# Prompt attention of a hybrid decoder layer: masks added by TensorE, and value products in two column halves

## The chip, the cores and the metric

The kernel runs on one core of a Trainium2 chip. The time is the device time of one execution in microseconds. The kernel before took 2649.48 us, the median of three runs (2646.3, 2649.48 and 2649.58).

## The reference, cut to what matters

One inference step of one layer for a prompt of 1024 tokens and for 64 sampled tokens. The change touches only the attention of the prompt. Each of 8 query heads (2 key/value heads `g`, 4 query heads `j` for each) has three branches: over 63 compressed keys, over all earlier keys (the top 16 blocks of 64 are all there are in a prompt of 1024), and over a sliding window of 512 keys.

```
def _masked_softmax(s, mask):
    s = where(mask, s, NEG_INF)
    p = where(mask, exp(s - max(s)), 0)
    return p / sum(p)

compressed: mask = blk_end <= q_pos
selected:   mask = valid & (kpos <= pos)
window:     mask = (rel >= 0) & (rel < WINDOW)
o = softmax(q k^T * SCALE, mask) @ v              # for each branch, 64 columns of v
out = g0 * o_cmp + g1 * o_slc + g2 * o_win
```

All of it is fp32. Everything else of the layer (projections, the S5 branch, the attention of the sampled tokens, merge, FFN) is as it was.

## The kernel before, in words

The program is a row of phases, each a block with one instruction stream for each engine: projections, S5, compression, attention of the sampled tokens, `phase_prompt` (968 to 1333 us of the profiled execution), a GLU product, merge, output product and the two FFN products. Between two phases the engines meet at a barrier.

`phase_prompt` works through 192 units in a fixed order written out by `prompt_units`: for each `j` of 4, for each tile `i` of 128 query tokens of 8, for each `g` of 2, the branches CMP (63 keys), SLC (`i`+1 tiles of 128 keys) and WIND (`min(i, 4)`+1 tiles). So a unit with small `i` is short, and one with `i` = 7 has 8 and 5 tiles. For each unit:

- `score` on TensorE (PE): queries times keys, in float32r with the keys split in a high and a low part (`k_hi` L2198, `k_lo` L2199; `c_hi` L2192, `c_lo` L2193 for CMP). The queries are the weights (128 columns), the keys stream past, up to 512 columns for one instruction. The two products of a piece accumulate in PSUM.
- `maximum` on VectorE (DVE): adds the causal mask to the last 128 scores (L2321), in WIND with `i` >= 4 also `behind_win` to the first 128 (L2323), in CMP `cmp_mask` to all 63 (L2319); then the negated row maximum (L2325).
- `exponentials` on ScalarE (ACT): exp with the sum of the row (L2286).
- `transpose` on PE: each 128x128 tile of probabilities (L2213, CMP L2210) into one of two PSUM buffers, which `take` copies to `pT`, DVE the even groups of up to four tiles and ACT the odd ones.
- `values` on PE: each transposed tile as weights (128 columns) times 64 columns of v in fp32, summed over the tiles (L2226; CMP, with 63 rows, L2223). The trace has two records for each fp32 product.
- after six units DVE weighs the three results by gate and row sum (L2343 to L2349), and after each `j` eight transposes bring the outputs into feature order.

PE's order is `transpose(u)`, then the scores of units that may start (up to 4 ahead, as 5 PSUM banks allow: `score_plan`), then `values(u - 1)`. The other phases also use narrower weights: L1836 (the values of the sampled tokens) multiplies four quarters of 32 weight columns, each with its own 32 PSUM rows, and L1803/L1804 two halves of 64.

SP loads the masks and then brings `hT` back from DRAM for the phases behind. GpSimd (POOL) prepares `c_hi`, `c_lo` and the later pieces of `k_hi`, `k_lo`, `qs`.

Of the kernel before, what the change touches and what calls it, by code (L numbers as in the profile page):

```python
# [8 lines left out]
F32R = mybir.dt.float32r  # L9
# [7 lines left out]
P = 128  # L17
# [2054 lines left out]
def phase_prompt(nc, d, r):  # L2072
# [8 lines left out]
    with ExitStack() as ctx:  # L2081
# [4 lines left out]
        causal = sb("causal", [P, P])  # L2086
        behind_win = sb("behind_win", [P, P])
        cmp_mask = sb("cmp_mask", [P, TT, NC_P])
# [29 lines left out]
        @block.sync  # L2118
        def _(sp):
            for dst, name in ((causal, "causal"), (behind_win, "behind_win"), (any_cmp, "any_cmp")):  # L2120
                sp.dma_start(dst[:], d[name]).then_inc(m_ld, 16)
            sp.dma_start(cmp_mask[:], d["cmp_mask"]).then_inc(m_ld, 16)
            sp.dma_start(r["hT"][:, :, 0:TOK], d["hT_kept"]).then_inc(h_ld, 16)
            sp.wait_ge(h_ld, 16)
# [47 lines left out]
        def _(pe):  # L2172
# [11 lines left out]
            def score(u):  # L2184
# [5 lines left out]
                if br == CMP:  # L2190
                    s = s_ps[:, 512 * s_at[u]:512 * s_at[u] + NCE]
                    pe.matmul(s, q, c_hi[:, g, :], start=True, stop=False)  # L2192
                    ins = pe.matmul(s, q, c_lo[:, g, :], start=False, stop=True)  # L2193
                else:
                    s, k0, n = scores_of(u), tiles[0] * P, len(tiles) * P
                    for at in range(0, n, 512):
                        w = min(512, n - at)
                        pe.matmul(s[:, at:at + w], q, k_hi[:, g, br - 1, k0 + at:k0 + at + w], start=True, stop=False)  # L2198
                        ins = pe.matmul(s[:, at:at + w], q, k_lo[:, g, br - 1, k0 + at:k0 + at + w], start=False, stop=True)  # L2199
# [16 lines left out]
            def values(u):  # L2216
# [7 lines left out]
                else:  # L2224
                    for m, t in enumerate(tiles):
                        ins = pe.matmul(o_ps[:, g, br, :], pT[u % 2][:, m, :], v_nat[:, t, br, own(g)],  # L2226
                                        start=(m == 0), stop=(m == len(tiles) - 1))
# [9 lines left out]

            for v in starts[0]:
                score(v)
# [33 lines left out]
        def _(act):  # L2273
            copy = lambda out, in_: act.activation(out, in_, ACT.Copy)
            cols = slice(0, PIECES[1])
            for g in range(NKV):
                copy(qs[0][own(g), g, cols], qkT[own(g), 0, cols]).then_inc(hi_set, 1)
                copy(k_hi[own(g), g, :, cols], qkT[own(g), NG:NG + 2, cols]).then_inc(hi_set, 1)
                copy(k_hi[other(g), g, :, cols], qkT[own(g), NG:NG + 2, cols]).then_inc(hi_set, 1)

# [19 lines left out]
        def _(dve):  # L2300
# [10 lines left out]
            dve.wait_ge(m_ld, 64)  # L2311

            def maximum(u):
# [4 lines left out]
                if br == CMP:  # L2318
                    link(dve.tensor_tensor(s[:, 0:n], s[:, 0:n], cmp_mask[:, i, :], ALU.add))  # L2319
                else:  # L2320
                    link.put(dve.tensor_tensor(s[:, n - P:n], s[:, n - P:n], causal[:], ALU.add))  # L2321
                    if br == WIND and i >= WT:
                        link.put(dve.tensor_tensor(s[:, 0:P], s[:, 0:P], behind_win[:], ALU.add))  # L2323
                    link.sync()
# [644 lines left out]
def constants():  # L2969
# [23 lines left out]
    out.update(causal=mask(k > q), behind_win=mask(k <= q),  # L2993
# [92 lines left out]
```

## Time and profile before

| | before |
|---|---|
| median of 3 runs | 2649.48 us |
| the profiled execution | 2647.24 us |
| its span | 2645.6 us |
| PE busy | 2379.7 us (90%), 17882 instructions |
| weight loads (PEld) busy | 2079.5 us (79%) |
| DVE busy | 1171.3 us (44%) |
| ACT busy | 796.6 us (30%) |
| POOL busy | 235.9 us (9%) |
| mean granted clock of TensorE | 0.922 of 2.4 GHz |

"Busy" is the share of time in which an engine has an instruction under way; a PE record includes the time that a product takes to pass through the array, so records overlap, and the distance from start to start tells how fast they go. Full clock (1.00 in the rows) is 2.4 GHz, 0.50 is 1.2 GHz. Between 968 and 1331 us of the span lies the phase of the change. A row of busy time by stretch gives start:end, its length, then for PE, PEld, DVE, ACT and POOL the busy us with the number of instructions, then the granted clock, the DMA engines' busy share and GB/s. In rows 6 the stretches are, to the whole microsecond, the query tiles `i` = 3 of the first `j`, `i` = 0 to 3 of the third and `i` = 2 of the fourth.

### The profile page before, as it was taken

How to read it: one execution, taken by the hardware profiler on the slowest of the kernel's cores; microseconds unless marked ns; L12 is line 12 of the kernel's file. 1: busy time of each engine (PE TensorE's matmuls, PEld its weight loads, DVE VectorE, ACT ScalarE, POOL GpSimd, SP SyncE). 2: the span in 40 equal slices, each digit the busy share in tenths (PEclk: the TensorE clock that was granted, in tenths of full speed). 3: DMA queues.
4: the chain of work that ended last, by engine and by line, in shares of the span. 5: the costliest groups of instructions: out<-in, count | busy, mean ns of one | idle time of the engine just before them, and what ended most of it. 6: DMA issues, size and time to landing. Idle time of an engine off the chain costs nothing. (4 is left out here: it accounts for less than half of the span.)

```text
span 2645.6 us, 44711 instructions
## 1 busy us (share of the span) xinstructions
PE 2379.7 (90%) x17882; PEld 2079.5 (79%) x17882; DVE 1171.3 (44%) x2127; ACT 796.6 (30%) x1513; POOL 235.9 (9%) x294
## 2 busy tenths in 40 slices
PE   7995886999968769999969999897999998999998
PEld 3553666999954458888848888686999998999998
DVE  2542862555534456777723111134121212555554
ACT  2221142444423334445421011112111112444443
POOL 0000321111011241110000000131000000000000
PEclk9997876999969967899989999898999998999999
DMA  4105301333243520000021101131211112112122
GB/s 157 67 0 163 64 1 68 130 131 135 67 173 151 235 93 1 1 1 1 1 64 25 48 24 48 67 93 60 75 47 41 46 42 89 40 48 75 48 74 75
DMA packets 133725, 183.24 MB, mean 69 GB/s; under 512 B 21952, under 2 KB 111744, under 8 KB 125088
## 3 DMA queue, kind: packets, MB, share of 16 engines
q1 hardware_dynamic: 117776, 91.91, 12.1%
q0 software_dynamic: 13664, 85.46, 8.5%
q10 hardware_dynamic: 2160, 4.14, 0.4%
q8 instruction: 86, 1.41, 0.2%
q14 instruction: 39, 0.32, 0.0%
HBM read 162.46 MB, written 23.16 MB: 70 GB/s over the span
## 5 line engine op out<-in xcount | busy, mean ns | idle before, releaser
L2956 DVE TENSOR_TENSOR f_a_lo<-aT,f_a_hi 128x1088 fp32r<-128x1088 f32 x128 | 164.0, 1290 | 99.0 <-ACT f_a_hi L2918 97.8
L1287 PE MATMUL c_h_ps<-c_xT_hi,c_w_hi 64*128 64x256 f32 (+1 forms) x1152 | 199.6, 312 | 0.9 <-ACT c_xb L1414 0.6
L1287 PE MATMUL c_h_ps<-c_xT_hi,c_w_lo 64*128 64x256 f32 (+1 forms) x1152 | 188.2, 292 | 0.0
L1287 PE MATMUL c_h_ps<-c_xT_lo,c_w_hi 64*128 64x256 f32 (+1 forms) x1152 | 188.1, 292 | 0.0
L2889 PE MATMUL f_ps<-f_a_hi,f_w_hi 128*128 128x384 f32 (+1 forms) x768 | 172.0, 332 | 10.8 <-DVE f_a_lo L2956 10.8
L2733 PE MATMUL e_ps<-e_h_hi,e_w_hi 128*128 128x384 f32 (+1 forms) x768 | 169.9, 329 | 11.6 <-DVE e_h_lo L2780 11.6
L2918 ACT ACTIVATE f_a_hi<-aT 128x1088 fp32r<-128x1088 f32 x128 | 141.8, 1112 | 118.6 <-PE f_ps L2889 118.2
L2889 PE MATMUL f_ps<-f_a_lo,f_w_hi 128*128 128x384 f32 (+1 forms) x768 | 170.2, 329 | 0.0
L2889 PE MATMUL f_ps<-f_a_hi,f_w_lo 128*128 128x384 f32 (+1 forms) x768 | 170.2, 329 | 0.0
L2733 PE MATMUL e_ps<-e_h_lo,e_w_hi 128*128 128x384 f32 (+1 forms) x768 | 169.7, 329 | 0.0
L2770 DVE TENSOR_TENSOR e_w_lo<-aT,e_w_hi 128x1024 fp32r<-128x1024 f32 x32 | 39.2, 1225 | 294.8 <-ACT e_w_hi L2743 294.8
L2733 PE MATMUL e_ps<-e_h_hi,e_w_lo 128*128 128x384 f32 (+1 forms) x768 | 169.7, 329 | 0.0
L374 PE MATMUL z_ps<-w_qkv,hs 128*128 128x512 f32 (+1 forms) x432 | 160.8, 532 | 5.9 <-DMA w_qkv<-in_w_in 5.9
L2286 ACT ACTIVATE pr_prob<-pr_s_ps,pr_nmax 128x63 f32<-128x63 f32 (+6 forms) x192 | 109.6, 571 | 169.5 <-DVE pr_nmax L2325 167.8
L2226 PE MATMUL pr_o_ps<-kept,pr_pT 128*128 128x64 f32 x1056 | 155.6, 296 | 1.1 <-DVE pr_pT L2263 1.0
L1516 DVE TENSOR_TENSOR c_xT_lo<-c_t_ps,c_xT_hi 128x512 fp32r<-128x512 f32 (+1 forms) x144 | 93.1, 647 | 142.1 <-ACT c_xT_hi L1407 138.8
L2446 PE MATMUL m_ps<-m_h_hi,m_w_hi 128*128 128x384 f32 (+1 forms) x384 | 134.1, 349 | 19.8 <-DVE m_h_lo L2495 19.8
L2226 PEld LDWEIGHTS pr_o_ps<-kept,pr_pT 128*128 128x128 f32 x1056 | 145.8, 212 | 5.0 <-DVE pr_pT L2263 2.4
L1287 PEld LDWEIGHTS c_h_ps<-c_xT_hi,c_w_hi 64*128 64x128 f32 x1152 | 139.4, 201 | 10.2 <-issue 5.3
L374 PEld LDWEIGHTS z_ps<-w_qkv,hs 128*128 128x128 f32 x432 | 82.0, 192 | 81.9 <-issue 76.1
L2733 PEld LDWEIGHTS e_ps<-e_h_hi,e_w_hi 128*128 128x128 f32 x768 | 131.7, 188 | 12.0 <-issue 12.0
L2889 PEld LDWEIGHTS f_ps<-f_a_hi,f_w_hi 128*128 128x128 f32 x768 | 131.6, 189 | 11.1 <-issue 11.1
(476 smaller groups left out, 4965.6 us busy)
## 6 DMA issues: line engine op xcount, KB each, us to landing
aT<-in_w_ffn SPq DMA_DIRECT2D x32, 512.0 KB, 4.0
f_w<-in_w_ffn SPq DMA_DIRECT2D x32, 512.0 KB, 3.5
m_w_g<-in_w_in SPq DMA_DIRECT2D x16, 512.0 KB, 5.2
w_qkv<-in_w_in SPq DMA_DIRECT2D x8, 652.0 KB, 9.0
scratch_x<-o_x POOLq DMA_DIRECT2D x9, 512.0 KB, 4.9
hT<-scratch_x POOLq DMA_DIRECT2D x4, 1152.0 KB, 6.9
scratch_hT_kept<-hT SPq DMA_DIRECT2D x1, 4352.0 KB, 19.3
hT<-scratch_hT_kept SPq DMA_DIRECT2D x1, 4352.0 KB, 14.1
```

Of the source, the lines that this page charges most:

```text
L374: multiply = lambda b, c: pe.matmul(z_ps[:, b, 0:parts[b][1]], hs[k][:, c, :], w_qkv[:, c, parts[b][0]:sum(parts[b])], start=(c == 0), sto ...
L1287: ins = pe.matmul(h_ps[:, h, 0:n], w1_parts[wp][rows, v, 2 * c + l + CS * half, :], xT[c % RING][xp][rows, l * n + half:l * n + half + n], ...
L1516: dve.tensor_tensor(columns(xT[c % RING][1], b), transposed(b, c), columns(xT[c % RING][0].bitcast(F32), b), ALU.subtract).then_inc(x_low, 1)
L2226: ins = pe.matmul(o_ps[:, g, br, :], pT[u % 2][:, m, :], v_nat[:, t, br, own(g)], start=(m == 0), stop=(m == len(tiles) - 1))
L2286: act.activation(prob[u % AHEAD][:, 0:s.shape[1]], s, ACT.Exp, bias=nmax[:, u:u + 1], accum_out=sums[:, u:u + 1]).then_inc(exp_done, 1)
L2446: pe.matmul(ps[n % 2][:, g, 0:m], w_split[k][g][wp][:, t, :], h[hp][:, t, at:at + m], start=(t == 0 and e == 0), stop=(t == DT - 1 and e = ...
L2733: ins = pe.matmul(ps[k][:, b, 0:cols], w[k][wp][:, c, :], h[hp][:, c, at:at + cols], start=(c == 0 and m == 0), stop=(c == DT - 1 and m == 2))
L2770: dve.tensor_tensor(w[k][1][:], raw[k], w[k][0][:].bitcast(F32), ALU.subtract).then_inc(w_split, 1)
L2889: ins = pe.matmul(ps[f][:, b, 0:cols], w[m % 2][wp][:, k, f * P:(f + 1) * P], a[n % AB][ap][:, at:at + cols], start=(n == 0 and e == 0), s ...
L2918: copy = lambda out, in_: act.activation(out, in_, ACT.Copy)
L2956: dve.tensor_tensor(a_lo[n % AB][:], aT[:, KC * c + k, :], a_hi[n % AB][:].bitcast(F32), ALU.subtract).then_inc(a_split, 1)
```

## The change

Two things, both in `phase_prompt`.

The masks become one constant array (identity, causal mask, window mask, eight masks for CMP), loaded by one DMA and copied by ACT into float32r. PE adds them: a product of the identity (as weights) with the mask accumulates on the scores, right behind the products of the same piece. A piece that has a mask is 128 wide, so the scores are cut differently: where there was one piece of 512, 384 or 256 columns with the masked tile at its end, there are now two. DVE only takes the maximum.

The value products of SLC and WIND are issued in halves: for each tile of keys first weight columns 0 to 63 into PSUM rows 0 to 63, then columns 64 to 127 into rows 64 to 127. CMP's value product stays whole. A `nop` stands ahead of them.

```diff
--- before.py
+++ after.py
@@ -2083,9 +2083,8 @@
         pb = lambda name, shape: ctx.enter_context(nc.psum_tensor("pr_" + name + "_ps", shape, F32))
         sem = ctx.enter_context(Semaphores(nc, "pr_"))
         ident, qkT, v_nat, gates, kc_p, vc_p, oT, oTs = (r[n] for n in ("ident", "qkT", "v_nat", "gates", "kc_p", "vc_p", "oT", "oTs"))
-        causal = sb("causal", [P, P])
-        behind_win = sb("behind_win", [P, P])
-        cmp_mask = sb("cmp_mask", [P, TT, NC_P])
+        masks_f = sb("masks_f", [P, 3 * P + TT * NCE])
+        masks = sb("masks", [P, 3 * P + TT * NCE], F32R)
         any_cmp = sb("any_cmp", [P, 1])
         qs = [sb(f"qs{k}", [P, NKV, SEQ], F32R) for k in range(2)]
         k_hi = sb("k_hi", [P, NKV, 2, SEQ], F32R)
@@ -2117,9 +2116,9 @@
 
         @block.sync
         def _(sp):
-            for dst, name in ((causal, "causal"), (behind_win, "behind_win"), (any_cmp, "any_cmp")):
-                sp.dma_start(dst[:], d[name]).then_inc(m_ld, 16)
-            sp.dma_start(cmp_mask[:], d["cmp_mask"]).then_inc(m_ld, 16)
+            sp.dma_start(masks_f[:], d["prompt_masks"]).then_inc(m_ld, 16)
+            sp.dma_start(any_cmp[:], d["any_cmp"]).then_inc(m_ld, 16)
+            sp.wait_ge(m_ld, 32)
             sp.dma_start(r["hT"][:, :, 0:TOK], d["hT_kept"]).then_inc(h_ld, 16)
             sp.wait_ge(h_ld, 16)
 
@@ -2190,13 +2189,21 @@
                 if br == CMP:
                     s = s_ps[:, 512 * s_at[u]:512 * s_at[u] + NCE]
                     pe.matmul(s, q, c_hi[:, g, :], start=True, stop=False)
-                    ins = pe.matmul(s, q, c_lo[:, g, :], start=False, stop=True)
+                    pe.matmul(s, q, c_lo[:, g, :], start=False, stop=False)
+                    ins = pe.matmul(s, masks[:, 0:P], masks[:, 3 * P + i * NCE:3 * P + (i + 1) * NCE], start=False, stop=True)
                 else:
                     s, k0, n = scores_of(u), tiles[0] * P, len(tiles) * P
-                    for at in range(0, n, 512):
-                        w = min(512, n - at)
+                    edges = {n - P: P, **({0: 2 * P} if br == WIND and i >= WT else {})}
+                    at = 0
+                    while at < n:
+                        w = P if at in edges else min(512 - at % 512, n - P - at)
                         pe.matmul(s[:, at:at + w], q, k_hi[:, g, br - 1, k0 + at:k0 + at + w], start=True, stop=False)
-                        ins = pe.matmul(s[:, at:at + w], q, k_lo[:, g, br - 1, k0 + at:k0 + at + w], start=False, stop=True)
+                        ins = pe.matmul(s[:, at:at + w], q, k_lo[:, g, br - 1, k0 + at:k0 + at + w],
+                                        start=False, stop=at not in edges)
+                        if at in edges:
+                            ins = pe.matmul(s[:, at:at + P], masks[:, 0:P], masks[:, edges[at]:edges[at] + P],
+                                            start=False, stop=True)
+                        at += w
                 ins.then_inc(s_done, 1)
 
             def transpose(u):
@@ -2222,9 +2229,11 @@
                 if br == CMP:
                     ins = pe.matmul(o_ps[:, g, br, :], pT[u % 2][0:NC_P, 0, :], vc_p[:, own(g)], start=True, stop=True)
                 else:
+                    pe.nop(nofuse=True)
                     for m, t in enumerate(tiles):
-                        ins = pe.matmul(o_ps[:, g, br, :], pT[u % 2][:, m, :], v_nat[:, t, br, own(g)],
-                                        start=(m == 0), stop=(m == len(tiles) - 1))
+                        for rows in (own(0), own(1)):
+                            ins = pe.matmul(o_ps[rows, g, br, :], pT[u % 2][:, m, rows], v_nat[:, t, br, own(g)],
+                                            start=(m == 0), stop=(m == len(tiles) - 1))
                 ins.then_inc(pv_done, 1)
 
             def features(j):
@@ -2235,6 +2244,7 @@
                         ins = pe.transpose(pt_ps[n % 2][:, m, :], o_j[j % 2][:, 4 * k + m, :], ident[:])
                     ins.then_inc(pt_done, 1)
 
+            pe.wait_ge(masks_set, 1)
             for v in starts[0]:
                 score(v)
             for u in range(U):
@@ -2277,6 +2287,8 @@
                 copy(qs[0][own(g), g, cols], qkT[own(g), 0, cols]).then_inc(hi_set, 1)
                 copy(k_hi[own(g), g, :, cols], qkT[own(g), NG:NG + 2, cols]).then_inc(hi_set, 1)
                 copy(k_hi[other(g), g, :, cols], qkT[own(g), NG:NG + 2, cols]).then_inc(hi_set, 1)
+            act.wait_ge(m_ld, 32)
+            copy(masks[:], masks_f[:]).then_inc(masks_set, 1)
 
             def exponentials(u):
                 s = scores_of(u)
@@ -2308,20 +2320,13 @@
                 for rows in (own(g), other(g)):
                     dve.tensor_tensor(k_lo[rows, g, :, cols], qkT[own(g), NG:NG + 2, cols], k_hi[own(g), g, :, cols],
                                       ALU.subtract).then_inc(lo_set, 1)
-            dve.wait_ge(m_ld, 64)
+            dve.wait_ge(m_ld, 32)
 
             def maximum(u):
                 _, i, _, br, _ = units[u]
                 s = scores_of(u)
                 n = s.shape[1]
                 dve.wait_ge(s_done, u + 1)
-                if br == CMP:
-                    link(dve.tensor_tensor(s[:, 0:n], s[:, 0:n], cmp_mask[:, i, :], ALU.add))
-                else:
-                    link.put(dve.tensor_tensor(s[:, n - P:n], s[:, n - P:n], causal[:], ALU.add))
-                    if br == WIND and i >= WT:
-                        link.put(dve.tensor_tensor(s[:, 0:P], s[:, 0:P], behind_win[:], ALU.add))
-                    link.sync()
                 dve.tensor_reduce(nmax[:, u:u + 1], s[:, 0:n], X, ALU.max, negate=True).then_inc(max_set, 1)
 
             def coefficients(u):
@@ -2990,9 +2995,10 @@
     q, k = np.arange(P)[:, None], np.arange(P)[None, :]
     mask = lambda hidden: np.where(hidden, NEG, 0.0).astype(np.float32)
     ends = CS * np.arange(NC_P) + CL - 1
-    out.update(causal=mask(k > q), behind_win=mask(k <= q),
-               cmp_mask=mask(ends[None, None, :] > (P * np.arange(TT)[None, :] + q)[:, :, None]),
-               any_cmp=(q >= CL - 1).astype(np.float32))
+    ends = CS * np.arange(DH) + CL - 1
+    rows = [np.eye(P, dtype=np.float32), mask(k > q), mask(k <= q),
+            mask(ends[None, None, :] > (P * np.arange(TT)[None, :] + q)[:, :, None]).reshape(P, TT * DH)]
+    out.update(prompt_masks=np.concatenate(rows, 1), any_cmp=(q >= CL - 1).astype(np.float32))
     out.update(win_mask=win_mask, new_mask=new_mask)
     out.update(gsum=gsum, gspread=np.ascontiguousarray(gsum.T), in_page=(np.arange(P, dtype=np.int32) % (PAGE // CS))[:, None])
     return out
```

How that moves PE's instructions, first where the units are long. PE's order at the last query tile of the first `j` (`i` = 7), from CMP's values of one `g` on: transposes, the scores of WIND, the values of SLC, the next CMP unit. Before:

```order
 L2223 MATMUL pr_o_ps<-vc_p,pr_pT 128x64
 L2213 MATMUL pr_pt_ps<-ident,pr_prob 128x128 x5
 L2198 MATMUL pr_s_ps<-pr_k_hi,pr_qs 128x512
 L2199 MATMUL pr_s_ps<-pr_k_lo,pr_qs 128x512
 L2198 MATMUL pr_s_ps<-pr_k_hi,pr_qs 128x128
 L2199 MATMUL pr_s_ps<-pr_k_lo,pr_qs 128x128
 L2226 MATMUL pr_o_ps<-kept,pr_pT 128x64 x8
 L2210 MATMUL pr_pt_ps<-ident,pr_prob 63x128
```

and now:

```order
 L2230 MATMUL pr_o_ps<-vc_p,pr_pT 128x64
 L2220 MATMUL pr_pt_ps<-ident,pr_prob 128x128 x5
 L2200 MATMUL pr_s_ps<-pr_k_hi,pr_qs 128x128
 L2201 MATMUL pr_s_ps<-pr_k_lo,pr_qs 128x128
 L2204 MATMUL pr_s_ps<-pr_masks 128x128
 L2200 MATMUL pr_s_ps<-pr_k_hi,pr_qs 128x384
 L2201 MATMUL pr_s_ps<-pr_k_lo,pr_qs 128x384
 L2200 MATMUL pr_s_ps<-pr_k_hi,pr_qs 128x128
 L2201 MATMUL pr_s_ps<-pr_k_lo,pr_qs 128x128
 L2204 MATMUL pr_s_ps<-pr_masks 128x128
 L2235 MATMUL pr_o_ps<-kept,pr_pT 64x64 x16
 L2217 MATMUL pr_pt_ps<-ident,pr_prob 63x128
```

Four products of scores have become eight, and eight value products sixteen halves. The same at `i` = 1, where SLC and WIND have two tiles each. Before, from a transpose of CMP on:

```order
 L2210 MATMUL pr_pt_ps<-ident,pr_prob 63x128
 L2198 MATMUL pr_s_ps<-pr_k_hi,pr_qs 128x256
 L2199 MATMUL pr_s_ps<-pr_k_lo,pr_qs 128x256
 L2226 MATMUL pr_o_ps<-kept,pr_pT 128x64
 L2213 MATMUL pr_pt_ps<-ident,pr_prob 128x128
```

and now:

```order
 L2217 MATMUL pr_pt_ps<-ident,pr_prob 63x128
 L2200 MATMUL pr_s_ps<-pr_k_hi,pr_qs 128x128
 L2201 MATMUL pr_s_ps<-pr_k_lo,pr_qs 128x128
 L2200 MATMUL pr_s_ps<-pr_k_hi,pr_qs 128x128
 L2201 MATMUL pr_s_ps<-pr_k_lo,pr_qs 128x128
 L2204 MATMUL pr_s_ps<-pr_masks 128x128
 L2235 MATMUL pr_o_ps<-kept,pr_pT 64x64 x2
 L2220 MATMUL pr_pt_ps<-ident,pr_prob 128x128
```

Two score products have become five. On DVE, in the first units of the phase, the order was:

```order
 L2319 TENSOR_TENSOR pr_s_ps<-pr_s_ps,pr_cmp_mask 128x63
 L2325 TENSOR_REDUCE pr_nmax<-pr_s_ps 128x1
 L2321 TENSOR_TENSOR pr_s_ps<-pr_s_ps,pr_causal 128x128
 L2325 TENSOR_REDUCE pr_nmax<-pr_s_ps 128x1
 L2321 TENSOR_TENSOR pr_s_ps<-pr_s_ps,pr_causal 128x128
 L2325 TENSOR_REDUCE pr_nmax<-pr_s_ps 128x1
```

and is now a row of maxima alone:

```order
 L2330 TENSOR_REDUCE pr_nmax<-pr_s_ps 128x1 x4
 L2270 COPY pr_pT<-pr_pt_ps 63x128
 L2330 TENSOR_REDUCE pr_nmax<-pr_s_ps 128x1 x2
```

## Rows read from the trace of the kernel before

**Rows 1.** Busy time by stretch of the phase (start:end us, length), granted clock last

```profile
968.00:1060.00 92.00, 88.37 (x498) 79.83 (x499) 64.94 (x172) 38.65 (x120) 30.60 (x30) 0.70 0.10 40
1060.00:1150.00 90.00, 85.89 (x603) 77.25 (x602) 67.66 (x192) 43.80 (x132) 8.03 (x6) 0.91 0.01 1
```

**Rows 2.** Groups by line: busy us, mean ns, idle us before and its releaser

```profile
L2226 PE MATMUL pr_o_ps<-kept,pr_pT 128*128 128x64 f32 x1056 | 155.6, 296 | 1.1 <-DVE pr_pT L2263 1.0
...
L2321 DVE TENSOR_TENSOR pr_s_ps<-pr_s_ps,pr_causal 128x128 f32<-128x128 f32 x128 | 37.6, 294 | 22.5 <-PE pr_s_ps L2199 19.8
...
L2319 DVE TENSOR_TENSOR pr_s_ps<-pr_s_ps,pr_cmp_mask 128x63 f32<-128x63 f32 x64 | 14.4, 224 | 15.5 <-PE pr_s_ps L2193 15.5
```

**Rows 3.** Waits of 968 to 1331: engine and line, releaser: us, times, longest

```profile
ACT pr_prob L2286 <- DVE pr_nmax L2325: 167.8, 149, 3.4
...
PEld pr_o_ps L2223 <- issue: 21.1, 39, 2.9
```

**Rows 4.** Timeline of PE at full clock: start us, us to the end, instruction, count

```profile
1200.01 0.39 PE L2199 MATMUL pr_s_ps<-pr_k_lo,pr_qs 128*128 128x512 f32 x1
1200.24 0.28 PE L2198 MATMUL pr_s_ps<-pr_k_hi,pr_qs 128*128 128x256 f32 x1
1200.36 0.28 PE L2199 MATMUL pr_s_ps<-pr_k_lo,pr_qs 128*128 128x256 f32 x1
1200.57 0.43 PE L2223 MATMUL pr_o_ps<-vc_p,pr_pT 63*128 63x64 f32 x2
1200.93 0.76 PE L2213 MATMUL pr_pt_ps<-ident,pr_prob 128*128 128x128 f32 x5
...
1202.17 1.27 PE L2226 MATMUL pr_o_ps<-kept,pr_pT 128*128 128x64 f32 x10
1203.29 0.27 PE L2210 MATMUL pr_pt_ps<-ident,pr_prob 128*63 128x128 f32 x1
```

**Rows 5.** Timeline of PE in the phase of the sampled tokens: quarters and halves

```profile
871.87 0.60 PE L1817 MATMUL a_p_ps<-ident,a_s_all 128*128 128x128 f32 x4
872.39 0.65 PE L1836 MATMUL a_o_ps<-a_vx,a_pT 128*32 128x64 f32 x32
872.98 0.65 PE L1796 MATMUL a_s_ps<-a_kT,a_qs 128*64 128x256 f32 x4
...
873.49 0.20 PE L1803 MATMUL a_new_ps<-kept,a_qs 128*64 x1
873.50 0.20 PE L1804 MATMUL a_new_ps<-kept,a_qs 128*64 128x8 f32 x1
873.55 0.20 PE L1803 MATMUL a_new_ps<-kept,a_qs 128*64 x1
```

**Rows 6.** Busy time by stretch, one query tile each: j 0, j 2 and, last, j 3

```profile
1003.00:1019.00 16.00, 16.00 (x70) 14.39 (x69) 7.81 (x21) 5.60 (x15) 0.00 (x0) 0.50 0.00 1
...
1157.00:1166.00 9.00, 6.52 (x51) 5.45 (x49) 6.90 (x26) 4.05 (x16) 0.00 (x0) 1.00 0.01 3
1166.00:1176.00 10.00, 9.27 (x40) 8.63 (x41) 6.67 (x23) 4.10 (x15) 0.00 (x0) 0.52 0.00 1
1176.00:1184.00 8.00, 7.96 (x58) 6.67 (x57) 7.28 (x23) 4.53 (x16) 0.00 (x0) 0.96 0.00 0
1184.00:1193.00 9.00, 8.84 (x69) 7.88 (x68) 6.64 (x18) 3.97 (x11) 0.00 (x0) 1.00 0.01 2
...
1261.00:1272.00 11.00, 10.96 (x55) 9.25 (x55) 7.46 (x22) 4.63 (x15) 0.00 (x0) 0.65 0.00 0
```

**Rows 7.** Timeline around a wait of PE in the seventh query tile

```profile
1220.83 1.01 ACT L2286 ACTIVATE pr_prob<-pr_s_ps,pr_nmax 128x896 f32<-128x896 f32 x1 [2.43 <-DVE pr_nmax L2325]
...
1222.51 0.29 PE L2210 MATMUL pr_pt_ps<-ident,pr_prob 128*63 128x128 f32 x1 [0.35 <-issue]
```

**Rows 8.** Timeline at the phase's start

```profile
964.42 1.69 ACT L2274 ACTIVATE pr_k_hi<-kept 64x768 fp32r<-64x768 f32 x2
...
968.27 0.42 PE L2192 MATMUL pr_s_ps<-pr_c_hi,pr_qs 128*128 128x64 f32 x1 [9.75 <-POOL pr_c_lo L2139]
```

## The prediction, made before the run

> **What bounds the kernel now.** I read first the busy time by stretch over the phase of the change. There the reader is to see PE busy for 88 of 92 us and 86 of 90 us, weight loads for 80 and 77, DVE for 65 and 68, and a granted clock of 0.70 in the first stretch and 0.91 in the second [rows 1]. So PE is the bound of the phase, DVE is not far behind, and the clock is not always full. Second, the groups by line: value products are the largest, 1056 records, and the mask additions cost DVE 37.6 + 14.4 us [rows 2] and, for the 32 of the window's start at the same 0.29, 9.3: 61 us. Third, the waits: the largest is ACT's for the row maximum, 167.8 us [rows 3]. ACT is no bound, so that wait alone costs nothing; what PE itself waits for is small, 21.1 us before the values of CMP [rows 3]. Fourth, the timeline of PE, for the real pace. Ten records of value products start at 1202.17 and the next row at 1203.29: 0.112 us each, though each streams only 64 columns [rows 4]. Score products of 256 columns stand 0.12 us apart and one of 512 columns takes 0.23 us [rows 4]. Below 256 columns the pace is the same 0.112: the load of 128 weight columns sets it, not the columns that stream.
>
> The Trainium skill (TensorE: Matmul & The Clock Gate, LDWEIGHTS) has a load's time as its weight columns divided by 1.2 GHz, 107 ns for 128 columns. The trace agrees, with 112 ns. By that rule a load of 64 columns is 53 ns.
>
> **Value products in halves.** 1056 records are 528 products, 0.224 us each. After, each is four records, two for each half. The phase of the sampled tokens shows halves: the first half's record starts at 873.49, the other half's at 873.50, the first's next at 873.55 [rows 5]. The halves run beside each other, and a step of 64 weight columns takes 0.06 us. The quarters with 64 streamed columns, as here, run 32 records from 872.39 to before 872.98, eight steps of four, so a step is at most 0.07 us including what follows [rows 5]. I take 0.057. A value product is then two steps, 0.114 us, and 528 x (0.224 - 0.114) = 58 us less.
>
> Each change between whole and divided array costs. L1817's four transposes start at 871.87 and go at about 0.11, so they are issued by 872.30; the quarters start at 872.39, 0.09 later. Eight steps of 0.057 end at 872.85, and the next row stands at 872.98, another 0.13 [rows 5]. CMP's product of 63 rows shows the pair of changes within the phase: from 1200.36 to 1200.93 is 0.57 us where three records at 0.112 would take 0.34, so 0.23 [rows 4]. The first load on each side can't be hidden, about 0.03 and 0.05 more; I take 0.29 for a pair. SLC and WIND have 128 units and each is now such an island between transposes and scores: 128 x 0.29 = 37 us. The value part is worth 58 - 37 = 21 us less on PE; a unit of fewer than 2.6 tiles loses. Bounds: 0.23 for a pair gives 29 us less, and 0.35 gives 13 less.
>
> The Trainium skill (TensorEngine Tiling (Array Packing), Key Properties) says that changing the tiling mode, not just the tile, drains TensorE. It speaks against this change, and rows 4 and 5 agree with 0.09 to 0.13 us on each side.
>
> **Masks on PE.** 224 products are added (64 CMP, 128 causal, 32 of the window's start), each with its own load: 224 x 0.112 = 25 us. Cutting the pieces adds 104 pairs of high and low products (in 13 of the 16 SLC and WIND lengths, for each `g` and `j`). A pair of 256 becomes two of 128: 4 x 0.112 instead of 2 x 0.118, 0.21 more. Pairs of 384 and 512 become 256 + 128 and 384 + 128. With 0.17 for a product of 384 (between the rows for 256 and 512) that is 0.11 more. Summed over the lengths this is 14 us. PE gets 39 us more for masks, so 39 - 21 = 18 us more work in all, if the clock were always full. At the nearest bound a mask product costs only its 128 columns, half of 0.112, and the sum falls by 12.
>
> **Masks off DVE.** 61 us less busy. Where DVE or what waits for it holds PE, this counts. By query tile (both `g`, one `j`, full clock), PE's work changes by +1.4 us (`i` = 0), +1.8, +1.0, +0.5, +0.1, +0.3, -0.1 and -0.4 (`i` = 7): short units pay for islands and masks, long ones gain.
> - `i` = 4 to 7: PE is full but for waits like that of rows 7: a transpose held for 0.35 us by a buffer that ACT empties only behind an exp, which had itself waited for DVE's maximum, which stands behind the causal mask. There are about two in each query tile. With 0.3 to 0.5 us less on DVE ahead of them most go. I take 0.5 us for each tile, 2.0 for each `j`. Together with PE's work: -2.1.
> - `i` = 0 of the later `j`: 9 us with DVE busy for 6.9, loads for 5.5 [rows 6]. Here DVE is the bound. It loses 2 x (2 x 0.29 + 0.22) = 1.6, PE gains 1.4; I take -1.0.
> - `i` = 1: the clock is 0.52 and loads are busy for 8.6 of 10 us [rows 6]. PE is the bound, and at half clock its +1.8 is nearer 2.9. `i` = 2 is at 0.96 in one `j` and at 0.65 in another, 8 us and 11 [rows 6]: +1.2. `i` = 3, at full clock: +0.5.
> - the first `j` runs at 0.50 through `i` = 3, 16 us where a later `j` takes 9.5 (1184 to 1193 and a little more) [rows 6]: +0.9, +2.9, +1.4, +0.4.
>
> First `j`: 5.6 - 2.1 = +3.5. Each later one: -1.0 + 2.9 + 1.2 + 0.5 - 2.1 = +1.5, three of them +4.5. The sum is +8 us.
>
> **Start of the phase.** PE now also waits for the masks in float32r. PE's first product waits for POOL until 968.27; ACT's earlier copies end at 966.1 [rows 8]. A copy of 896 columns is about 1 us on ACT (its exp of 896 takes 1.01 [rows 7]), so it ends near 967 to 967.6 if the load is in by then: hidden, at worst 1 us. The load of `hT` now waits for the masks on SP; no one in this phase reads it, and it has 360 us.
>
> Against the profiled execution, 2647.2 us, the sum is 2655. The median of the three runs stands 2.2 us above it and one run 0.9 below, so I leave the figure at 2655.
>
> **Rivals.**
> 1. *Faster, by the clock.* Before, the clock falls behind `i` = 0, where PE is idle most, and `i` = 1 is run at 0.52 [rows 6]. With DVE lighter and PE fuller in `i` = 0 it may not fall. Then the PE work of `i` = 1, 9.27 us at 0.52, is 4.8, with 1.8 more and the pauses about 7.4 us, where the forecast has 10 + 2.9. `i` = 2 takes 8 + 1 = 9 where it takes 11 at 0.65, in two `j` of three. That is 7 us less for each later `j`, on average. If all three stay up, 2655 - 22 = 2633; one or two give 2641 to 2648. For it: the fall comes only where PE waits. Against it: the new pauses at each island add idle time of their own.
> 2. *Slower, by the clock.* The first `j` is full of work for PE from `i` = 2 on and still stays at 0.50 to the end of `i` = 3 [rows 6]. In the later ones it rises in `i` = 2, when long score products come. These are now cut to 256 + 128. If a later `j` stays low through `i` = 3 it loses about 10 us (16 for 9.5, and part of `i` = 2): 2665 for one, 2675 for two.
> 3. *Faster, by the chain through DVE.* ACT's 167.8 us of waiting [rows 3] say that the chain from scores to exp is long. If it holds PE more often than the timeline shows, and PE's masks partly hide, 10 to 15 us more are won: 2640 to 2645.
> 4. *The halves don't run beside each other.* Four steps of 0.057 are 0.228, as before, and the 58 us don't come: 2713. Rows 5 speak against it.
>
> **How the numbers follow.** My forecast 0.40; rival 1 0.25; rival 2 0.17; rival 3 0.14; rival 4 0.02; another 0.02 that the changes between array modes are nearly free, 2620. A change under 0.2%, 5.3 us, is about what can't be told from none. The forecast's own range is 2645 to 2664, a good third of it within 0.2%. From the cases: faster 0.38, same 0.19, slower 0.43. The range 2634 to 2670 leaves out the far ends of rivals 1 and 2 and the last two.
>
> **What would show it.** Value records in pairs 0.01 us apart, steps of 0.057; about 0.1 us idle on each side of a burst. Score products below 256 columns still at 0.112, mask products too. DVE about 210 us in the phase. Query tile 3 at full clock slightly longer than 9.5 us, tile 7 slightly shorter than before. The clock by query tile decides between the forecast and rivals 1 and 2. It is wrong if a burst costs much more or less than 0.29 beyond its steps, or if the clock of `i` = 1 to 3 is another.

## The result: 2619.7 us, 1.0% faster

The changed kernel takes 2619.67 us (median of 4 runs, 2617.64 to 2622.25), the kernel before on the same chip 2648.35. The ratio is 0.990, with a 95% interval of 0.9873 to 0.9927. The forecast was 2655, the range 2634 to 2670: sign and size were wrong. Executions more than 1.5% above the fastest of their kernel count as slow and are left out of the ratios (one each of e1 and e4 below, 2688.15 and 2724.58 us, which the medians and ranges there still include).

The profiled execution of the changed kernel takes 2618.84 us. The head of its page, and its counts of busy time:

```profile
span 2617.3 us, 47527 instructions
...
PE 2360.6 (90%) x19370; PEld 2062.2 (79%) x19370; DVE 1123.8 (43%) x1903; ACT 795.5 (30%) x1514; POOL 236.0 (9%) x294
```

DVE has lost 47.5 us, PE 19 although it has 1488 records more (1056 halves, 224 mask products, 208 of the cuts). From PE's first product of the phase to DVE's last weighing of results (L2348, L2343 before) there are 329.6 us where there were 362.7, 33.1 less. The span is only 28.3 shorter, as the phases ahead and behind, which the change does not touch, took 3.1 and 1.7 us more this time. Busy time by stretch (columns as in [rows 1]), first the two stretches of [rows 1], then four query tiles of the third `j`, `i` = 0 to 3:

```profile
968.00:1060.00 92.00, 86.12 (x857) 78.28 (x858) 59.87 (x125) 42.92 (x127) 34.47 (x35) 0.80 0.13 50
1060.00:1150.00 90.00, 88.57 (x1091) 80.14 (x1091) 60.46 (x150) 47.34 (x153) 12.52 (x7) 1.00 0.01 2
1145.60:1153.20 7.60, 6.84 (x62) 5.83 (x61) 5.05 (x19) 3.86 (x16) 0.00 (x0) 1.00 0.01 2
1153.20:1160.00 6.80, 6.62 (x72) 5.80 (x71) 4.91 (x16) 3.77 (x15) 0.00 (x0) 1.00 0.02 4
1160.00:1168.10 8.10, 8.10 (x94) 7.33 (x94) 5.79 (x16) 4.44 (x15) 0.00 (x0) 1.00 0.00 0
1168.10:1177.00 8.90, 8.90 (x111) 7.90 (x111) 5.78 (x16) 4.03 (x12) 0.00 (x0) 1.00 0.01 2
```

The granted clock is 1.00 in all four query tiles, where [rows 6] has 0.52 for `i` = 1 of the same `j`, and 0.96 and 0.65 for `i` = 2 of the third and the fourth. That is the first thing to see. The groups of the phase by line, as in [rows 2]:

```profile
L2330 DVE TENSOR_REDUCE pr_nmax<-pr_s_ps 128x1 f32<-128x63 f32 (+6 forms) x192 | 103.9, 543 | 59.2 <-PE pr_s_ps L2204 38.5 <-PE pr_s_ps L2193 17.5
...
L2235 PE MATMUL pr_o_ps<-kept,pr_pT 128*64 128x64 f32 x2112 | 91.6, 231 | 1.9 <-DVE pr_pT L2273 1.9
```

And its waits, as in [rows 3]:

```profile
ACT pr_prob L2298 <- DVE pr_nmax L2330: 136.0, 122, 3.6
...
PEld pr_o_ps L2230 <- issue: 3.5, 9, 0.8
```

ACT waits less for the maxima (136.0 us, before 167.8), and DVE waits more for PE: 59.2 us ahead of its maxima, mostly for the mask products (L2204, L2193), where it was 22.5 and 15.5 ahead of its mask additions [rows 2]. PE's wait before CMP's values has gone from 21.1 us to 3.5. PE's timeline at full clock, in a tile of five tiles of keys (`i` = 4):

```profile
1179.78 0.33 PE L2201 MATMUL pr_s_ps<-pr_k_lo,pr_qs 128*128 128x384 f32 x1
1179.95 0.22 PE L2200 MATMUL pr_s_ps<-pr_k_hi,pr_qs 128*128 128x128 f32 x1
1180.01 0.27 PE L2201 MATMUL pr_s_ps<-pr_k_lo,pr_qs 128*128 128x128 f32 x1
1180.12 0.28 PE L2204 MATMUL pr_s_ps<-pr_masks 128*128 128x128 f32 x1
1180.33 0.80 PE L2235 MATMUL pr_o_ps<-kept,pr_pT 128*64 128x64 f32 x20
1181.06 0.32 PE L2217 MATMUL pr_pt_ps<-ident,pr_prob 128*63 128x128 f32 x1
1181.13 0.28 PE L2191 MATMUL pr_s_ps<-pr_c_hi,pr_qs 128*128 128x64 f32 x1
```

From the mask product to the transpose are 0.94 us; between them lie the values of five tiles, twenty half records. Before, the ten whole records took 1.12 [rows 4] and the step into them 0.11 as any other: 1.23. The island saves 0.29 us in a unit of five tiles. By the prediction's figures it would be 5 x 0.11 - 0.29 = 0.26.

### Query tile by query tile

The time from one of DVE's weighings (L2348; L2343 before) to the next is the time of a query tile. Worked out that way from each trace, in us, with the granted clock where it is not 1.00:

| | before `j` 0 | after `j` 0 | before `j` 2 | after `j` 2 |
|---|---|---|---|---|
| `i` 0 | 12.00 @0.50 | 14.50 @0.50 | 8.03 | 7.56 |
| `i` 1 | 10.14 @0.50 | 11.56 @0.50 | 9.97 @0.52 | 6.86 |
| `i` 2 | 13.11 @0.50 | 12.03 @0.78 | 7.92 @0.96 | 8.09 |
| `i` 3 | 16.12 @0.50 | 9.92 @0.89 | 9.55 | 8.84 |
| `i` 4 | 12.51 @0.87 | 11.13 | 11.65 | 11.10 |
| `i` 5 | 12.28 | 11.79 | 12.29 | 11.79 |
| `i` 6 | 13.12 | 12.39 | 13.11 | 12.39 |
| `i` 7 | 12.90 | 12.14 | 12.90 | 11.90 |

`j` 1 and 3 of after are as `j` 2 within 0.3 us (only the last tile of all is 10.15, before 12.07). In before the clock falls in each later `j` (0.80, 0.62 and 0.68 in `i` = 0 to 2 of `j` 1; 0.52 and 0.66 in `i` = 1 and 2 of `j` 3). Two things are mixed here, and the split is worked out from rows at full clock: every tile of before was seen at 1.00 but `i` = 1, for which the run e5 below gives at most 6.80, and `i` = 2, for which it gives 7.79. The low clock then cost before 20 us in `j` 0 and 15 in the later ones, and costs after 17 and 0. So about 19 of the 33 us come from the clock, and about 14 from the work and the waits at full clock (3.4 for each `j`, and 1.0 more in the last tile). Of the 19, the 15 of the later `j` are the firm part. For `j` 0 the low clock was priced against the tiles of a later `j`, but its first tile also has to fill the pipeline: in the run e7 below it took 11.78 us at 0.93, where the same tile of a later `j` takes 7.56 at 1.00. So 20 and 17 are upper bounds, and their difference of 3 is less sure.

### The profile page after: what moved, and what is told of

It reads as the page before. It is cut to its first block and busy times, and to the rows that moved or that the text cites. A ratio compares the mean times of both kernels' runs of the same rounds, so it can differ in the third digit from the quotient of the medians.

```text
span 2617.3 us, 47527 instructions
## 1 busy us (share of the span) xinstructions
PE 2360.6 (90%) x19370; PEld 2062.2 (79%) x19370; DVE 1123.8 (43%) x1903; ACT 795.5 (30%) x1514; POOL 236.0 (9%) x294
## 5 line engine op out<-in xcount | busy, mean ns | idle before, releaser
L2298 ACT ACTIVATE pr_prob<-pr_s_ps,pr_nmax 128x63 f32<-128x63 f32 (+6 forms) x192 | 109.3, 570 | 138.8 <-DVE pr_nmax L2330 136.0
L1287 PEld LDWEIGHTS c_h_ps<-c_xT_lo,c_w_hi 64*128 64x128 f32 x1152 | 139.6, 201 | 0.0
L1287 PEld LDWEIGHTS c_h_ps<-c_xT_hi,c_w_lo 64*128 64x128 f32 x1152 | 139.6, 201 | 0.0
```

What stands on the lines that cost most here:

```text
L1287: ins = pe.matmul(h_ps[:, h, 0:n], w1_parts[wp][rows, v, 2 * c + l + CS * half, :], xT[c % RING][xp][rows, l * n + half:l * n + half + n], ...
L2298: act.activation(prob[u % AHEAD][:, 0:s.shape[1]], s, ACT.Exp, bias=nmax[:, u:u + 1], accum_out=sums[:, u:u + 1]).then_inc(exp_done, 1)
```

## The experiments

All are timed beside the kernel before on the same chip. The theory after the first look: with the masks off DVE, PE idles less in `i` = 0 and 1 and its clock stays up; less work by the halves and a shorter chain through DVE give the rest. Its rivals: the halves alone do it, and the masks cost PE what they give; or the clock goes its own way, whatever the kernel does.

**Masks on PE, value products whole** (e1), and **halves, masks on DVE** (e2).

The edits are cut to the lines that matter.

```diff
 e1: from the changed kernel              e2: the kernel before with
-pe.nop(nofuse=True)
-for rows in (own(0), own(1)):            +pe.nop(nofuse=True)
-    ins = pe.matmul(o_ps[rows, ...],     +for rows in (own(0), own(1)):
-        pT[u % 2][:, m, rows], ...)      +    ins = pe.matmul(o_ps[rows, ...],
+ins = pe.matmul(o_ps[:, ...],            +        pT[u % 2][:, m, rows], ...)
+    pT[u % 2][:, m, :], ...)
```

> The changed kernel with the value products whole again, as before: the masks alone. It tells which of the two edits brought the full clock in the first query tiles of the later heads. If the masks did (DVE lighter, PE fuller), the clock stays at 1.00 from the second j on here too, and the time is the changed kernel's 2620 us plus what halves are worth by themselves, 20 to 27 us: about 2643, query tile 3 of the third j about 9.6 us. Rival: the halves brought it. Then the clock falls again behind query tile 0, PE carries 37 us more of masks and cuts, and the time is 2665 to 2680. Second rival: both edits are needed, with the same sign here as the first rival.

> The kernel before with only the value products in halves; DVE adds the masks as before. If the masks brought the clock, it still falls behind query tile 0 of the later heads, and only the value part is saved, less what DVE then holds: 8 to 20 us, 2630 to 2640. If the halves brought the clock, the full clock adds some 20 us: 2610 to 2620, below the changed kernel. At query tiles 5 to 7 PE's wait ahead of the CMP transpose should grow from 0.35 us, since PE arrives earlier behind the same chain of DVE and ACT.

**No masks at all** (e3): the three additions on DVE are deleted and nothing takes their place, so its output is not the reference's. **Masks twice** (e4): DVE's additions stay, and PE adds zeros in the same products and cuts as the changed kernel, value products whole.

> The kernel before with DVE's mask additions left out and nothing in their place: scores behind the query are not masked, so the output is another. It shows DVE's relief without any added work of PE. Theory: the lighter DVE alone shortens PE's waits in the first two query tiles, which keeps the clock up: 25 to 35 us less than before, 2613 to 2623. Rival: the clock is held by the work that PE got in its place; then without it the clock still falls in the later heads and only the waits at query tiles 4 to 7 and part of tile 0 go, 8 to 14 us: 2634 to 2640.

> The kernel before, values whole, DVE adds the masks as before, and PE gets the changed kernel's pieces and mask products too, with zeros as mask: PE's added work without DVE's relief. By the theory that DVE's relief holds the clock it falls as before and PE's 37 us come on top at partly half clock: 2680 to 2695. By the rival that PE's own fullness holds it, the clock stays up in the later heads, 20 us come back, and the time is 2655 to 2670.

| | median us (lowest to highest) | ratio to before, 95% |
|---|---|---|
| e1 masks only | 2648.71 (2639.49 to 2688.15) | 1.0028 (0.9998 to 1.0057) |
| e2 halves only | 2626.52 (2622.66 to 2636.93) | 0.9942 (0.9925 to 0.9959) |
| e3 no masks | 2618.25 (2610.57 to 2630.79) | 0.9911 (0.9884 to 0.9939) |
| e4 masks twice | 2690.87 (2673.46 to 2724.58) | 1.0229 (1.0152 to 1.0306) |

(before 2643.45. The ratios are the recorded ones and not quotients of the medians; for e4 that quotient is 1.018.) Against what was expected: e3 and e4 came out as the theory had them, e1 fell between the theory's 2643 and the rival's 2665 to 2680, and e2 between 2630 to 2640 and 2610 to 2620. The parts don't add: masks alone gain nothing, halves alone 0.6%, both 1.0%. The clock is mixed into these totals; what the parts do without it is seen in the long tiles. One row of busy time for each kernel, `i` = 4 to 6 of the last `j`, at full clock. Before:

```profile
1281.93:1318.87 36.94, 35.45 (x274) 32.22 (x273) 28.63 (x76) 19.41 (x53) 0.00 (x0) 1.00 0.00 1
```

The changed kernel:

```profile
1255.51:1290.79 35.28, 35.28 (x455) 32.44 (x456) 23.40 (x52) 20.04 (x55) 0.00 (x0) 1.00 0.01 2
```

e1, masks only:

```profile
1302.65:1341.58 38.93, 38.93 (x324) 37.60 (x323) 23.30 (x51) 19.96 (x55) 0.00 (x0) 1.00 0.01 1
```

e2, halves only:

```profile
1274.79:1310.82 36.03, 32.49 (x409) 27.06 (x408) 28.52 (x77) 19.40 (x53) 0.00 (x0) 1.00 0.01 2
```

e3, no masks:

```profile
1251.41:1287.31 35.90, 35.79 (x278) 32.66 (x277) 23.17 (x51) 19.55 (x55) 0.00 (x0) 1.00 0.00 1
```

With halves alone PE is busy for 32.49 of 36.03 us: 3 us of work have gone, but only 0.9 of time. The waits of its load queue in the same stretch:

```profile
PEld pr_pt_ps L2210 <- issue: 3.0, 3, 1.1
PEld pr_pt_ps L2213 <- issue: 1.7, 5, 0.4
```

The longest of these waits, in time order:

```profile
1301.53 1.01 ACT L2288 ACTIVATE pr_prob<-pr_s_ps,pr_nmax 128x896 f32<-128x896 f32 x1 [2.44 <-DVE pr_nmax L2327]
1302.53 0.59 ACT L2276 ACTIVATE pr_pT<-pr_pt_ps 128x512 f32<-128x512 f32 x1
1303.21 0.29 PE L2210 MATMUL pr_pt_ps<-ident,pr_prob 128*63 128x128 f32 x1 [1.00 <-issue]
```

ACT can't do the exp until DVE has the maximum, empties the buffer of transposes (L2276) behind it until 1303.12, and PE's next transpose starts 0.09 us later: the chain of [rows 7], where PE waited for 0.35 us. e2's expectation had this wait grow, and it did. After has no such wait in its stretch. With the masks alone PE is busy without a break, 38.93 us: the wait is gone, the work is more. With both, PE is again full and the halves are worth 38.93 - 35.28 = 3.65 us instead of 0.9. Two things differ between these two cases, though: the masks are off DVE, and they are on PE. In e4, where DVE still adds them, PE is busy for 38.81 of the 39.16 us of these tiles, so the added work alone fills PE too. Halves on top of e3 or of e4 were not run, so it is not shown which of the two makes the halves' gain real. What the rows do show: DVE's relief is worth 1.0 us alone (before less e3), and with the halves in place at least 0.75 (36.03 to 35.28), although PE takes on the masks in that step.

Differences of the tiles at full clock measure the terms (us; `i` = 1 of before is e5's 6.80, with its filler, so the 0.9 is an upper bound):

| | `i` 0 | 1 | 2 | 3 | 4 | 5 | 6 | 7 |
|---|---|---|---|---|---|---|---|---|
| DVE relieved (e3 - before) | -1.5 | -0.9 | -0.4 | -0.9 | -0.4 | -0.3 | -0.3 | -0.3 |
| masks and cuts on PE (e1 - e3) | +0.7 | +0.8 | +0.8 | +0.8 | +1.0 | +1.0 | +1.0 | +0.9 |
| halves (after - e1) | +0.3 | +0.2 | -0.1 | -0.6 | -1.0 | -1.2 | -1.4 | -1.4 |

Over four `j` these are -20, +28 and -21 us: -13, the 14 of the result but for rounding and the last tile. e4 agrees with e1 in the long tiles (12.28, 13.02 and 13.85 against 12.11, 13.01 and 13.82 for `i` = 4 to 6): once PE has the masks' work and whole products, relief of DVE is worth nearly nothing there. In `i` = 0 it is worth 0.9 (8.15 against 7.24).

**The clock.** In the profiled executions, e1 kept it in `j` 1 and 3 and lost it in `j` 2; e3 lost it in `j` 1 alone; e2 and e4 in all three. Busy time of e1 by stretch: `i` = 0 and 1 of `j` 1, then `i` = 0 to 3 of `j` 2:

```profile
1074.90:1082.10 7.20, 6.51 (x57) 5.98 (x55) 4.90 (x17) 3.52 (x14) 0.00 (x0) 1.00 0.01 2
1082.10:1088.80 6.70, 6.17 (x55) 5.86 (x54) 5.00 (x17) 3.77 (x15) 0.00 (x0) 1.00 0.00 0
1158.80:1166.00 7.20, 6.51 (x57) 5.98 (x55) 4.90 (x17) 3.52 (x14) 0.00 (x0) 1.00 0.01 2
1166.00:1177.30 11.30, 10.78 (x53) 10.31 (x52) 5.25 (x16) 4.40 (x16) 0.00 (x0) 0.54 0.00 1
1177.30:1192.60 15.30, 15.30 (x71) 14.83 (x70) 5.98 (x15) 5.23 (x16) 0.00 (x0) 0.50 0.01 1
1192.60:1210.20 17.60, 17.60 (x80) 16.94 (x79) 5.85 (x14) 4.86 (x15) 0.00 (x0) 0.50 0.00 0
```

The first and the third row are alike to the hundredth, and a fall follows only the second time. Once low, PE is busy for all of 15.3 and 17.6 us and still at 0.50. That one fall cost e1 some 28 us (64.9 us for `i` = 1 to 4 where the same tiles of `j` 1 take 36.4). Only one execution of each kernel was profiled, but the mean granted clock of every execution is on record. Of e1's ten, six took 2639.49 to 2648.77 us at 0.930 to 0.933, and the other four, the profiled one among them, 2664.15 to 2688.15 at 0.925 to 0.916: the falls come and go from one execution to the next, and its spread goes with them. The same holds for the others. e2's profiled execution is the longest of its ten (2636.93 at 0.923, where the ten have a median of 0.931), so its three falls are not typical of it. The kernel before has four executions at 0.930 or more among the 55 timed here, all beside e1 to e4; they took 2633.76 to 2636.51 us, 14 to 17 more than the changed kernel's 2619.67. That is what remains where the clock is alike, and it agrees with the 14 above, though the chip is another. The changed kernel's eight executions, with e8 below, are all at 0.931 to 0.935. So the rival of a clock that goes its own way holds in part: it varies in every kernel, but how often it stays up depends on the kernel. And the halves alone raise it too: the median is 0.931 for e2 as for e3, and 0.927 for the kernel before beside them.

To see whether filling PE is enough, **e5** takes the kernel before and issues each high product of the scores three times in `i` = 0 and 1; **e7** takes the changed kernel and puts twelve products ahead of the phase's first scores. **e6** is the changed kernel with the pieces uncut: the mask product goes between the high and the low product of an uncut piece. **e8** is the changed kernel again. The edits are cut again.

```diff
 e5 (also for c_hi)
+for _ in range(2 if i < 2 else 0):
+    pe.matmul(s[:, at:at + w], q, k_hi[...], start=True, stop=True)
 e6
-w = P if at in edges else min(512 - at % 512, n - P - at)
+w = min(512, n - at)
 pe.matmul(s[:, at:at + w], q, k_hi[...], start=True, stop=False)
+for e, m in edges.items():
+    if at <= e < at + w:
+        pe.matmul(s[:, e:e + P], masks[:, 0:P], masks[:, m:m + P], start=False, stop=False)
 ins = pe.matmul(s[:, at:at + w], q, k_lo[...], start=False, stop=True)
 e7
+for _ in range(12):
+    pe.matmul(s_ps[:, 0:512], ident[:], qkT[:, 0, 0:512], start=True, stop=True)
 pe.wait_ge(masks_set, 1)
```

> The kernel before, but in query tiles 0 and 1 each high product of scores is issued three times (the first two results are overwritten): PE gets more to do just where it waits, nothing else changes. Theory: the clock falls behind query tile 0 because PE has too little under way there; with the filler it stays up in the later heads, query tile 1 takes 7 to 8.5 us instead of 9 to 10, and 3 to 10 us are won although some 100 products are added. Rival: the waits for DVE themselves decide, the filler only makes PE late; the clock falls as before and the time is 3 to 12 us longer.

> The changed kernel with the pieces of scores uncut: the mask product is added between the high and the low product to the part of the piece that it concerns, so 208 products go and the 224 mask products stay. If each product below 256 columns costs the load of its 128 weight columns, 0.112 us, the cuts cost 14 us: 2604 to 2608 against the changed kernel's 2620. Rival: the mask term was oversized in the prediction because the cuts hide behind the longer products beside them; then 2616 to 2620.

> The changed kernel with 12 products that nobody reads, issued on PE while it waits for the first operands of the phase, so that the phase may start at full clock. Theory: the low clock of the first four query tiles costs 48.0 - 31.4 = 16.6 us (the same tiles of a later head at full clock): 2603 to 2606. Rival: in the first head PE is held by GpSimd's preparation of the later pieces of keys and queries, and the clock falls again: 2612 to 2620.

> The changed kernel once more, on the chip and in the rounds of these experiments. Expected 0.990 of the kernel before, and the clock at 1.00 from the second j on.

| | median us (lowest to highest) | ratio to before, 95% |
|---|---|---|
| e5 filler | 2648.64 (2644.29 to 2656.63) | 1.0003 (0.9973 to 1.0033) |
| e6 uncut | 2611.25 (2609.58 to 2613.18) | 0.985 (0.9786 to 0.9914) |
| e7 warm | 2627.54 (2613.39 to 2644.65) | 0.9912 (0.9879 to 0.9946) |
| e8 changed again | 2616.85 (2616.01 to 2625.18) | 0.9884 (0.9818 to 0.995) |

(before 2649.05.) The filler held the clock in `j` 1 and 2 and not in `j` 3, and as a whole gained nothing, neither the 3 to 10 us of its theory nor the loss of its rival: what the three later `j` win, the first tile takes back (16.76 us, before 12.00) with `i` = 7 (1.1 us more in three of the `j`). So more work for PE in the first two tiles holds the clock at times, with DVE as loaded as before; its ten executions have a median clock of 0.927, those of before beside it 0.923. That speaks for PE's fullness, but not as a rule: e4's PE is as busy in `i` = 0 of the later `j` (6.72 of 8.10 us, e5's 6.91 of 8.40), and its clock fell in all three. e8 came out as expected; it has the tiles of the changed kernel and no fall in the later `j`, while in `j` 0 its clock rose sooner (10.18 us for `i` = 2, after 12.03). e6 lies between its two ranges. e7 lies outside both of its own: the twelve products take time themselves (the first tile is 24.70 us with them, 14.50 without) and bring it a clock of 0.85, but then the clock falls, as its rival had it, and it falls again in `j` 1. The rival's reason, PE held by GpSimd, is not in the trace: from 983 to 1007 us PE's one wait is 3.8 us for DVE's weighing. Its rows, `i` = 0 and 1 of `j` 0, then `i` = 0 to 2 of `j` 1:

```profile
970.10:994.80 24.70, 21.68 (x97) 13.13 (x97) 13.46 (x25) 9.77 (x30) 22.70 (x29) 0.85 0.53 199
994.80:1007.20 12.40, 11.62 (x73) 10.46 (x73) 8.16 (x16) 4.08 (x15) 11.68 (x11) 0.51 0.01 1
1071.90:1081.50 9.60, 9.13 (x58) 7.80 (x57) 5.17 (x19) 3.94 (x16) 0.00 (x0) 0.67 0.00 0
1081.50:1093.30 11.80, 11.80 (x73) 10.49 (x74) 5.23 (x15) 4.33 (x16) 0.00 (x0) 0.50 0.00 1
1093.30:1107.50 14.20, 14.20 (x93) 12.90 (x94) 5.99 (x16) 5.00 (x16) 0.00 (x0) 0.50 0.01 2
```

So with the changed kernel's own tiles the clock can still fall; it did not in the later `j` of the two profiles of that kernel, e8 the second.

PE's idle time in `i` = 0 and 1 of a later `j` (summed from the gaps between its records, in a `j` whose `i` = 0 ran at 1.00), beside how many of the three later `j` fell:

| | idle us, `i` 0 + `i` 1 | fell |
|---|---|---|
| before | 3.21 | 3 of 3 |
| e2 halves only | 2.48 | 3 |
| e5 filler | 2.47 | 1 |
| e4 masks twice | 2.13 | 3 |
| e3 no masks | 1.90 | 1 |
| e10 uncut, long halves (below) | 1.51 | 0 |
| e9 long halves (below) | 1.32 | 0 |
| e1 masks only | 1.22 | 1 |
| e6 uncut | 1.12 | 0 |
| after, e8 | 0.97 | 0 of 6 |
| e7 warm | 0.97 | 1 |

Less idle time goes with fewer falls, loosely; no limit can be drawn from it, since the same instructions do both and each row is one execution. That the masks' move keeps the clock up because PE idles less is therefore argued, not shown.

**Halves where they pay** (e9, e10). The table has halves as a loss at `i` = 0 and 1. e9 is the changed kernel with halves only in units of at least three tiles, and e10 adds that to the uncut pieces of e6.

```diff
+halves = len(tiles) > 2
-for rows in (own(0), own(1)):
+for rows in (own(0), own(1)) if halves else (slice(0, P),):
```

> The changed kernel, but value products are halved only where a unit has three tiles or more; with one or two tiles they stay whole. By the two runs with masks on PE, halves cost 0.32 us in query tile 0 and 0.19 in tile 1 of a head at full clock (7.56 against 7.24, 6.86 against 6.67), so 2 us less over four heads: 2615 to 2618. Rival: the halves of the short units are part of what holds the clock up behind query tile 0, as the run with the masks alone lost it in one head; then single executions are 10 to 30 us longer and the spread is wide.

> Both: uncut pieces and halves only from three tiles on. If the two gains add, 2609 to 2611, where uncut alone had 2611. Rival: less work of PE in query tiles 0 and 1 lets the clock fall in some executions: median above 2611 and a spread of over 10 us.

e9 took 2615.05 us (2613.29 to 2628.29), 0.9901 (0.9873 to 0.9929) of before's 2646.12, and e10 2607.20 (2599.81 to 2619.32), 0.986 (0.9831 to 0.9888). e9's median lies at the edge of its expected 2615 to 2618; e10's is below the expected 2609 to 2611, with the wide spread of its rival. e10 is 7.9 us under e9, and e6 was 5.6 under e8 on their chip, so leaving the pieces uncut wins both times (the executions of e6 and e8 don't overlap, those of e9 and e10 do). e10's median is the lowest of all, but its interval touches that of the changed kernel, and e6's 0.985 can't be told from its 0.986. In the tiles each step can be seen: `i` = 0 and 1 of a later `j` take 7.56 and 6.86 in after, 7.22 and 6.66 in e9, 7.24 and 6.69 in e6, 6.84 and 6.43 in e10, all at 1.00; from `i` = 3 on e9 is as after. What e9 wins there `j` 0 takes back, where its clock rose later: 13.97 at 0.50 for `i` = 2, after has 12.03 at 0.78. The cuts: after less e6 is 0.32, 0.17, 0.22, 0.16, 0.32, 0.28, 0.18 and 0.1 for `i` = 0 to 7, so 1.8 for each `j` and 7 us in all. (A tile `i` = 0 has no piece to cut, but PE already issues scores of `i` = 1 in it; and e6 also moves the mask product between the two others, which is not measured apart.)

## Why the prediction was wrong

- **The clock (wrong, and the largest part).** The step that failed is that the forecast keeps the clock of the kernel before: it prices `i` = 1 of each later `j` at 0.52 (+2.9) and `i` = 2 as low in some of them (+1.2). It was 1.00 in both, in all three, and `j` 0 rose in `i` = 2 rather than behind `i` = 3: 19 of the 33 us. This is rival 1, at 0.25; its 2633 for the case that all three stay up is still 13 us too high, by the terms below. Its reason, DVE lighter and PE fuller in `i` = 0, agrees with the runs loosely (the table of idle times) and is not shown. Its counter-argument, the new pauses at each island, did not weigh: the idle of `i` = 0 and 1 fell from 3.21 to 0.97 us. Rival 2, the opposite, did not come in the changed kernel, but e1 shows it as it would be: its one fall cost 28 us, where 10 were priced. How often the clock falls in a given program stays open.
- **Masks on PE (mechanism right, size too large).** The terms were 25 for 224 mask products and 14 for the cuts, 39 in all; measured in the phase's time 28 (e1 less e3): 7 for the cuts (after less e6) and so 21 for the products, 0.094 us each. Every record below 256 columns was taken at 0.112. The timeline above shows the 128-wide high product and its low one only 0.06 us apart (1179.95, 1180.01) behind a piece of 384: I read it so that some of their time lies in what the long piece leaves free; no run isolates it.
- **Value halves (right).** 21 us less was the forecast and 21 came. The two halves' records start 0.006 us apart and a pair every 0.058, and the break-even lies between two and three tiles, as worked out. The Trainium skill (TensorEngine Tiling (Array Packing), Key Properties) says that a change of mode drains the array; the trace agrees: of the 0.94 us above, the mask product's step takes 0.11 and ten pairs 0.58, which leaves 0.25 us for the two changes (0.29 taken). But it was counted as if PE were always the bound. In `i` = 4 to 6 the halves alone give 0.9 us, and 3.65 with the masks moved to PE.
- **Masks off DVE (right in sum, wrong in place).** DVE's busy time fell by 47.5 us, not 61 (in the phase to 223 us, not 210): its records overlap, so durations summed give too much. Of what that is worth to PE the prediction took 2.4 us for `i` = 0 and 0.5 for each of `i` = 4 to 7, 4.4 for each `j`, and nothing for `i` = 1 to 3. Measured (e3 - before): 1.5, 0.9, 0.4, 0.9, 0.4, 0.3, 0.3 and 0.3, 5.0 for each `j`. The sum was near, by an error at `i` = 0 against ones at `i` = 1 to 3. At `i` = 3 it was read from PE busy for 8.84 of 9 us [rows 6] that there was nothing to gain. PE's busy time hides waits, since a record holds the pass through the array: with less on DVE the tile took 8.68.
- **At full clock.** The forecast's own terms were -18 (relief), +39 (masks) and -21 (halves), 0 in all; measured were -20, +28 and -21, that is -13. The masks' size is 11 of the difference, and rival 3, more won from the chain through DVE, did not come. The forecast's +8 came from paying the added work at low clock, in `i` = 1 and 2 of each `j` and in `i` = 0 of the first. Tile `i` = 3, which was to be slightly longer than 9.5 us, took 8.84.
- **Start of the phase (right).** The first product stands 6.5 us behind the block's start, before 6.4: the copy and the load are hidden.

```profile
L2191 PE MATMUL pr_s_ps<-pr_c_hi,pr_qs 128*128 128x64 f32 x64 | 18.4, 288 | 9.8 <-POOL pr_c_lo L2138 9.8
```

  The idle time before it is 9.8 us and POOL's `c_lo` still ends it, as in [rows 8].

## What to carry to other kernels

An engine held by another's chain gains little from less work of its own (0.9 of 3 us in the long tiles): try the chain and the work together, and measure each alone before one is dropped (halves alone 0.6%, masks alone 0, both 1.0%). Column halves for products with few streamed columns pay from three tiles on for each switch of the array's mode; put an addition that is to be accumulated between the products of an uncut piece rather than cutting the piece. Where the trace shows the clock falling in a stretch of short units, price its going and staying beside the work: here that was 19 of 33 us, more than all terms of the work together.

## What was not expected of the hardware

- The same instructions, at the same distances, were followed by 6.7 us at 1.00 in one head and 11.3 us at 0.54 in the next (e1). Once low, PE busy all the time did not bring the clock back in two whole tiles, 32.9 us, while the changed kernel's came back in a tile of 12.03 us.
- A full start does not keep the clock: with twelve more products ahead of the phase (e7) the first tile ran at 0.85, counted from the first of them, and the next was 12.42 us at 0.52.
- A mask product, with the identity as its weights, costs 0.094 us of the phase's time on average (e1 less e3, less the cuts), less than the 0.112 of a step of 128 weight columns [rows 4].
